# The bias of the value tiles as a matmul of 128 rows in place of one row

**Trace summary.** The page is one execution under the profiler, slowest core; times in us unless marked ns, Lnnn a source line. Parts: engine busy times, 40 slices in busy tenths (PEclk is TensorE's granted clock), DMA queues, the critical chain, the costliest instruction groups (busy, mean ns, idle before and its releaser), DMA issues.

```text
span 1295.9 us, 21767 instructions; the slowest of 8 cores (1293.8 to 1295.9 us)
## 1 busy us (share of the span) xinstructions
PE 1236.4 (95%) x7481; PEld 662.2 (51%) x7481; DVE 771.3 (60%) x1482; ACT 584.1 (45%) x1084; POOL 138.5 (11%) x169
## 2 busy tenths in 40 slices
PE   2689999999999999999999999999999999999995
PEld 0345565555555555545444455554555555454543
DVE  3488775544455454569777768754545455454577
ACT  3367543333333333377444666433333333333474
POOL 2100000000000000055221230000000000000060
PEclk9799999999999999999999999999999999999997
DMA  9999586535253433311100035420303031200025
GB/s 199 215 215 171 90 121 102 95 61 89 51 95 58 73 66 66 66 33 34 33 1 1 1 65 97 100 47 19 66 1 66 1 65 31 35 2 1 1 88 190
DMA packets 20842, 91.08 MB, mean 70 GB/s; under 512 B 2768, under 2 KB 7168, under 8 KB 12656
## 3 DMA queue, kind: packets, MB, share of 16 engines
q0 software_dynamic: 11552, 76.26, 33.3%
q1 hardware_dynamic: 9184, 13.43, 3.5%
HBM read 145.43 MB, written 11.01 MB: 121 GB/s over the span
## 4 chain that ended last, share of the span: by engine, by line
PE 89%; DVE 3%; DMA 3%; issue 2%; ACT 1%; POOL 1%; DVEq 0%; ACTq 0%; POOLq 0%
PE ps L1019 36%; PE ps L1045 35%; PE ps L1288 5%; PE ps L1201 4%; PE ps L1171 3%; DMA ring<-w_pack 3%; PE ps L858 2%; PE ps L652 1%; PE ps L595 1%; PE ps L1203 1%; DVE hT_sb L721 1%; DVE xT_sb L1327 1%; DVE hT_sb L708 1%; PE ps L1254 1%; DVE xT_sb L755 1%
## 5 line engine op out<-in xcount | busy, mean ns | idle before, releaser
L755 DVE SCALAR_TENSOR_TENSOR xT_sb<-ps,modT,xT_sb 128x384 f32<-128x384 f32 (+3 forms) x728 | 458.2, 637 | 426.0 <-PE ps L1045 379.5
L1019 PE MATMUL ps<-hT_sb,ring 128*128 128x384 bf16 (+2 forms) x2592 | 522.1, 346 | 2.8 <-ACT hT_sb L718 2.5
L1045 PE MATMUL ps<-arena,ring 128*128 128x384 bf16 (+3 forms) x2624 | 522.3, 343 | 1.7 <-DVE xT_sb L755 1.6
L1025 ACT ACTIVATE arena<-ps 128x384 bf16<-128x384 f32 (+3 forms) x324 | 170.0, 527 | 490.8 <-PE ps L1019 490.8
L1045 PEld LDWEIGHTS ps<-arena,ring 128*128 128x128 bf16 x2624 | 253.7, 98 | 218.2 <-issue 3.2
L1019 PEld LDWEIGHTS ps<-hT_sb,ring 128*128 128x128 bf16 x2592 | 251.4, 98 | 220.6 <-issue 5.1
L1027 ACT ACTIVATE arena<-arena 128x384 bf16<-128x384 bf16 (+3 forms) x324 | 181.2, 562 | 27.2
L570 POOL DMA_DIRECT2D ring<-w_pack x62 | 33.3, 538 | 850.0 <-PE ps L595 336.3
L644 POOL TENSOR_TENSOR sq<-sq 128x512 f32<-128x512 f32 (+3 forms) x77 | 88.7, 1152 | 181.6 <-ACT sq L640 175.7
L640 ACT ACTIVATE sq<-xT_sb 128x512 f32<-128x512 f32 (+1 forms) x88 | 50.3, 579 | 47.0 <-DVE xT_sb L755 31.8
L649 ACT ACTIVATE sq<-xT_sb 128x384 bf16<-128x384 f32 (+3 forms) x128 | 57.9, 500 | 22.2 <-DVE xT_sb L755 15.2
(11 more groups left out here) (103 smaller groups left out, 533.0 us busy)
## 6 DMA issues: line engine op xcount, KB each, us to landing
ring<-w_pack POOLq DMA_DIRECT2D x62, 1024.0 KB, 10.3
xT_sb<-x_pack POOLq DMA_DIRECT2D x3, 1536.0 KB, 39.1
xT_sb<-x_pack POOLq DMA_DIRECT2D x2, 2048.0 KB, 35.1
y_pack<-xT_sb SPq DMA_DIRECT2D x8, 512.0 KB, 2.8
y_pack<-xT_sb SPq DMA_DIRECT2D x8, 384.0 KB, 3.0
ring<-w_pool POOLq DMA_DIRECT2D x1, 1024.0 KB, 33.3
y_pack<-xT_sb SPq DMA_DIRECT2D x4, 256.0 KB, 2.9
arena<-sp_pack POOLq DMA_DIRECT2D x1, 736.0 KB, 17.1
```

The lines of the kernel that those rows point to most:

```text
L755: nodes.append(S.op("dve", lambda e: e.scalar_tensor_tensor(out=xs, in0=P_(v)[:, 0:n], scalar=mcol(l, vG, dco), in1=xs, op0=ALU.mult, op1= ...
L1019: mms = [(lambda e, dc=dc: e.matmul(P_(v)[:, 0:n], pv(key, 512)[:, dc, fc * 128:(fc + 1) * 128], hT.ap()[:, dc, c0:c0 + n], start=(dc == 0 ...
L1025: ev = S.op("act", lambda e: e.activation(out=av, in_=P_(v)[:, 0:n], func=AF.Relu), reads=[(v.key, 0, 1)], writes=ak, cost=c_act(n), vbs=[v])
L1045: mms.append((lambda e, fc=fc, av=av: e.matmul(P_(v)[:, 0:w], pv(key, 1024)[:, fc, dco * 128:(dco + 1) * 128], av, start=(fc == 0), stop=( ...
```

**Old kernel.**

| what | value |
|---|---|
| time, median of 3 runs | 1296.83 us (1296.55 to 1297.41) |
| the profiled execution's own time | 1297.52 us |
| its span, slowest core (others from 1293.8) | 1295.9 us |
| TensorE busy with matmuls | 1236.4 us, 95% |
| VectorE, ScalarE, GpSimd busy | 771.3, 584.1, 138.5 us |
| value matmuls, L1201 | 272, 64.4 us busy |
| bias matmuls, L1203 | 34, 13.1 us busy, 611.7 to 778.0 us |
| share of L1203 in the chain that ended last | 1% |
| granted TensorE clock from 590 to 790 us | 1.00 of full speed |

**Reference program.**

```python
def sgu_mixer(h, w_in, b_in, ln_g, ln_b, w_sp, b_sp, w_out):
    z = jax.nn.gelu(h @ w_in + b_in, approximate=False)
    u, v = jnp.split(z, 2, axis=-1)                                  # (B, L, D_SGU) each
    v = layer_norm(v, ln_g, ln_b)
    ...
    mixed = jnp.einsum('gts,bnsgc->bntgc', w_eff, vc) + b_sp.T[None, None, :, :, None]
    ...
    y = (u * mixed) @ w_out
```

**Change tried.** A second constant matrix `first`, 128 by 128, holds ones in its first row and zeros elsewhere. The bias row is loaded into all 128 partitions in place of one, and the bias matmul takes `first` and all rows of the bias tile, so that it sums over 128 rows, of which only the first contributes.

```diff
     ones = sb("ones", [128, 128], BF16)
+    first = sb("first", [128, 128], BF16)
...
     S.op("dve", lambda e: e.memset(ones.ap(), 1.0), writes=[("ones", 0, 1)])
+    S.op("dve", lambda e: e.memset(first.ap(), 0.0), writes=[("first", 0, 1)], cost=0.2)
+    S.op("dve", lambda e: e.memset(first.ap()[0:1, :], 1.0), reads=[("first", 0, 1)], writes=[("first", 0, 1)], cost=0.1)
...
-        S.op("pool", lambda e: e.dma_start(out=binv[0:1, :], in_=d_binv.ap()), writes=[AR(BINV, BINV + 2048)], stream="s_binv", cost=0.53, nbytes=4096)
+        S.op("pool", lambda e: e.dma_start(out=binv, in_=bass.AP(d_binv, 0, [[0, 128], [1, 1024]])), writes=[AR(BINV, BINV + 2048)], stream="s_binv", cost=0.53, nbytes=4096)
...
-            mms.append((lambda e, hf=hf, v=v: e.matmul(P_(v), ones.ap()[0:1, :], binv[0:1, hf * 512:(hf + 1) * 512], start=False, stop=True),
-                        [AR(BINV, BINV + 2048), ("ones", 0, 1)], 512))
+            mms.append((lambda e, hf=hf, v=v: e.matmul(P_(v), first.ap(), binv[:, hf * 512:(hf + 1) * 512], start=False, stop=True),
+                        [AR(BINV, BINV + 2048), ("first", 0, 1)], 512))
```

**Estimate beforehand.** The prediction took TensorE's own sequence in the gating mixer, from 625 us, as the bound. Removing 0.21 us at each of 31 bias matmuls, 6.4 us in all, it forecast 1290.3 us, range 1288.3 to 1293.2 us.

**Effect.** Faster: a run takes 0.5% less time than it did.

| what | before | after |
|---|---|---|
| time, median of all executions | 1296.83 us | 1290.87 us |
| ratio of after to before, 95% interval | | 0.995 [0.9938, 0.9963] |
| the profiled execution's own time | 1297.52 us | 1290.15 us |
| its span, slowest core | 1295.9 us | 1288.5 us |
| from the restart at L646/L649 to the first matmul of the sum that follows the mixing | 625.31 to 795.28, 169.97 us | 624.28 to 787.81, 163.53 us |

The account below looks back on a forecast made before the run.

Parts of the forecast that it names:

- What bounds the stage: Gating mixer, 625 us to the end of the value tiles: TensorE's own sequence sets the time; shortening it shortens the kernel.
- The size of one gap: Value tiles: nine matmuls including the one-row bias take 2.15 us, 1.94 at plain pitch; each bias matmul costs 0.21 us too much.
- The place of the gain: Gating mixer: three of 34 bias matmuls lie before the stop at 625 us; the other 31 save 31 x 0.21 = 6.4 us.
- The mechanism: At the 34 one-row weight loads: 14.4 us idle, read as a pipeline draining when rows go from 128 to 1 and back.
- The strongest way to no gain: At the bias matmuls: the extra 0.21 us belongs to the bias operands whatever their rows, gaps stay, 2.6 us added: 1299 us.
- delayed weight block: Bias load, 300 us before use: the larger load could hold up a weight block behind it by an estimated 2.6 us.

**Why the prediction was right.**

The main cause of the measured gain, 6.5 us between the medians of 1296.69 and 1290.15 us (6.0 by the medians of all executions): TensorE paid about 0.21 us each time it went from matmuls of 128 rows to one of a single row and back, and the change takes the switch out of 31 places on the chain that sets the end. From the restart of the chain near 625 us to the end of the mixing the traces give 169.97 us before and 163.53 us after, 6.44 us less, and 31 x 0.21 is 6.5; the forecast, which wrote 6.4, is right to within 0.1.

- What bounds the stage. The forecast took TensorE's own sequence as the bound from 625 us on. It was: the gain arrived whole at the end of the mixing, and the rest of the kernel took 500.6 us before and 500.7 after. The granted clock was 1.00, 2.4 GHz, in that stretch both times.
- The size of one gap. It was read from the kernel before: nine matmuls with the one-row bias among them took 2.15 us, and nine at the pitch of a run without it would take 1.94. After the change nine take 1.95. Half of the gap stood in the piece of the bias matmul (0.32 to 0.22 us), half in the piece behind it (1.83 to 1.73).
- The place of the gain. Three of the 34 bias matmuls were left out of the sum, because a wait for GpSimd follows them. That wait grew from 0.8 to 1.3 us, by 0.5 of the 3 x 0.21 = 0.6 that they saved; they gave the end nothing: from the first value matmul to the restart it is 15.47 us before and 15.48 after.
- The mechanism. The forecast read it from the idle time before the weight loads, without a test: TensorE drains when the row count goes from 128 to 1 and back. It said too that with 128 rows the load would run behind the matmul before, and now the load starts 0.21 us ahead of its own matmul. Four runs bear out that the price is one of switching, and narrow what switches. With the load into all partitions but the one-row matmul the kernel took 1296.80 us, as before. With 64 rows all gaps were back and it took 1296.73 us; with 65 rows none was there and it took 1290.38. With two one-row matmuls in a row the second cost 0.21 us and brought no new gap. So it isn't any change of the row count: the gap comes with the step between matmuls that fit in half of the array's rows and matmuls that don't. The Trainium skill, on its page TensorEngine Tiling (Array Packing), section Key Properties, states that changing the tiling mode, not just the tile, drains TensorE. The traces agree, if a matmul of up to 64 rows counts as another mode; the price was about 0.21 us for there and back here.
- The strongest way to no gain. The forecast named one: that the gap belonged to the bias operands whatever their rows, with a delayed weight block on top. It did not happen: the same operands at 65 and at 128 rows have no gap. The load landed in 10.9 us in place of 10.2, and TensorE waited for nothing between 290 and 609 us, before and after.

What the traces don't show is what the array does in those 0.21 us. That it empties is read from the idle time, from where the price vanishes and from the page. Another reading fits as well: each way costs 0.10 us, about one weight load (91 ns with one row, 98 with 128), so the price may be little more than two loads that are no longer hidden behind a matmul. No run separates the two. Whether 32 rows and 64 rows differ from one another was not run.

**What to carry to other kernels.**

A matmul with few rows (1 and 64 were run) between matmuls of 128 rows isn't small: look at the distance between starts, or at the chain of waits, not at its busy time, which was 385 against 379 ns. Filling its operands with zeros to more than 64 rows costs no time of the matmul and takes the gap out; where small matmuls must stay small, put them one behind the other, so that the switch is paid once: two in a row paid it once here. The price of 0.21 us was measured among matmuls of 512 columns at a granted clock of 1.00. Count only those behind the last wait of the stage for another engine.

**What was unexpected in the hardware.**

The step is sharp: between 64 and 65 rows, with nothing else changed, the idle time noted before the weight loads goes from 14.4 us in 34 places to none. And that idle time overstates the price: it is 0.42 us for each load, where 0.12 us stand before a load with the bias over 128 rows, while the end of the kernel moved by 0.21 us for each. One switch in before, start and duration of matmuls (PE) and weight loads (PEld), shows why:

```profile
636.25 1.89 PE L1201 MATMUL ps<-ring,hT_sb 128*128 128x512 bf16 x8
638.07 0.39 PE L1203 MATMUL ps<-arena,ones 1*128 1x512 bf16 x1
638.07 0.09 PEld L1203 LDWEIGHTS ps<-arena,ones 1*128 1x128 bf16 x1 [0.42 <-issue]
638.39 1.41 PEld L1201 LDWEIGHTS ps<-ring,hT_sb 128*128 128x128 bf16 x8 [0.23 <-issue]
```

The load of the one-row matmul starts together with its matmul, at 638.07 us. With the bias over 128 rows the load starts 0.21 us ahead of its matmul, and so behind the one before. So of the 0.42 us, 0.12 are there without a switch and 0.21 are the lost lead; only about 0.10 is added to the distance between starts on the way in, and about as much again on the way out. The eight matmuls ahead end at 638.14 us in this record, 0.07 us after the bias matmul started. Matmul ends are modelled in the profile, so this neither shows nor excludes that the array empties first.

In runs of 128-row matmuls, whose loads take 98 ns, the pitch is 0.216 us, 512 columns at 2.4 GHz (0.213 us) and hardly more, so these loads are hidden behind the matmuls. A page of the Trainium skill, TensorE: Matmul & The Clock Gate, says in Part 3 under What overlaps and what doesn't that weight loads overlap with running matmuls only when they go to other rows of the array. Taken alone, that sentence doesn't fit these traces: here all the loads go to the same 128 rows.
